# A third head's load, a root, two score products and two weight cuts moved in a stick-breaking attention kernel

## The chip, the cores and the metric

One Trainium2 chip, one core. The metric is device time in microseconds (us) for one execution of the whole program, the median of several runs. The kernel before takes 2539.27 us (three runs, 2537.24 to 2540.8).

## What is computed

A trunk of two layers on a sequence of 1024 tokens with 1024 channels, float32 in and out: a gated MLP mixer, a squared-ReLU MLP, one shared projection to keys and values, stick-breaking attention with 16 heads of 64 channels, an output projection, and a second squared-ReLU MLP. The change lies in the attention:

```python
q = (h @ b_w_q[j]).reshape(B, S, N_HEADS, HEAD_DIM)
q = _rmsnorm(q, q_norm_g[j]).transpose(0, 2, 1, 3)
# per block of 128 queries, for keys s < t only:
z = einsum("bhtd,bhsd->bhts", qb, kb) * HEAD_DIM ** -0.5
log_beta = log_sigmoid(z)
log_keep = where(causal, log_sigmoid(-z), 0.0)
between = cumsum(log_keep, axis=3, reverse=True) - log_keep
weights = where(causal, exp(log_beta + between), 0.0)
out = einsum("bhts,bhsd->bhtd", weights, vb)
...
x = x + g1 * (out @ b_w_out[j])
```

## The kernel before

Each engine runs its own hand-written instruction list, and semaphores tie the lists together. An engine takes its instructions strictly in order, so an instruction that waits holds back everything behind it. SyncE (SP) issues all the DMAs.

The token axis is stored reversed, so a strip b of a head (128 queries) has S - 128 b keys: eight strips of 1024, 896, ... 128 columns. One strip goes through four engines: TensorE makes the scores in pieces of up to 512 columns (lines 2980 and 2981, two matmuls a piece, the key's upper and lower part), ScalarE takes the sigmoid in place in PSUM (1541), VectorE runs the scan that gives the running product (2384), and GpSimd takes differences of it, which are the weights A (1037). Strips 0 to 3 have two pieces and strips 4 to 7 one, so a head has STEPS = 12 pieces. TensorE's list for one head is `phase`, twelve steps s. In each, beside a piece of this head's scores, it transposes blocks of the weights of the pair of heads before (`turn`, 3000; up to four 128x128 transposes, number n = 12 par + s), and in every fourth step it multiplies transposed weights with the values (`weigh`, 3015, eight matmuls). ScalarE's `phase` copies each transposed group out of PSUM (`at_copy`, 1552) and, at the step that ends a strip, takes its sigmoid (`sig`); VectorE's `phase` runs the scan at the same step (`stick`). par is 0 for the first head of a pair and 1 for the second.

Waits that matter here. The scores of strip 2 reuse PSUM banks of strip 0, so step 4 (s = 4) waits until the scan of strip 0 is done, s = 6 (strip 3) for the scan of strip 1 and s = 8 (strip 4) for the scan of strip 2 (FREED_BY). Step 0 of a head waits for that head's Q and K in SBUF. `turn` n waits until all copies but the last two before it are done (at_kept). `weigh` waits for the values VH and for copies; the first of all also waits for the last query unit's root (kq_sqrt).

Ahead of the loop over pairs stands a handover. The 16 units of the K and Q projections (c = 0 to 15) are made by TensorE, and heads 0 and 1 are scored early between them (`early`, 2943 and 2944; z_full counts their pieces). Each finished unit needs a square (KSQ), a column sum per head (`head_sums`, 2901, sixteen matmuls of 2 columns), a root on ScalarE (`kq_root`, 1493), a reciprocal and a scale on VectorE (`kq_inverse`, 2309 and 2320, into RQ), and a store of KOUT to memory by SP (`kq_store`, 912, two DMAs). The column sums of the last unit, 15, follow the first two score pieces of head 2 on TensorE; its root is put into ScalarE's list of head 2 behind step 3, and its reciprocal and scale into VectorE's at the same place. Head 2 is loaded by `load_qk(Count(1), 0)` (895 to 897, three DMAs into QK) in SP's list. Unit 15's PSUM is given back by `q_lo(15)` (2335), on which TensorE's first `turn` waits.

At the end, the last pair (heads 14 and 15) is only turned and weighed, in two more phases (h.c = 16 and 17). In them ScalarE and VectorE split the first tiles of the output projection's weights into an upper part (`cut_hi`, 414) and a lower part (`cut_lo`, 418); SP loads tile T_O + 2 once tile T_O has been split, then T_O + 3, then half of X.

Of the kernel before, what the change touches and what calls it, by code (L numbers as in the profile page):

```python
# [15 lines left out]
KT = D // P  # L16
# [6 lines left out]
HEADS = 16  # L23
# [29 lines left out]
T_O = T_Q + D // P  # L53
# [150 lines left out]
def build(nc, xT, cT, wt, modw, crow, modb, ng, vg, qkg, spw, spb, out):  # L204
    with ExitStack() as ctx:
# [210 lines left out]
        def cut_lo(dve, n):  # L416
            dve.wait_ge(sem["w_hi"], tiles_cut(n).v)
            dve.tensor_tensor(ring_view(W_LO, n), raw_view(n), ring_view(W_HI, n).bitcast(F32),  # L418
                              ALU.subtract).then_inc(sem["w_lo"], 1)
# [120 lines left out]
        def _(sp):  # L540
# [350 lines left out]
            def load_qk(j, par):  # L891

                dst = QK[:, par].bitcast(F32)
                r = slice(HD * par, HD * par + HD)
                sp.dma_start(dst[0:HD], QKD[j.v, r, 0:3]).then_inc(sem[f"qk_in{par}"], 16)
                sp.dma_start(dst[HD:P, 0:2], QKD[j.v, r, 0:2]).then_inc(sem[f"qk_in{par}"], 16)
                sp.dma_start(dst[HD:P, 2:3], QKD[j.v, r, 3:4]).then_inc(sem[f"qk_in{par}"], 16)


            def kq_store(c):  # L900
                kind, j, out_of, done = c // KT, c % KT, KOUT[c % 2][:].bitcast(F32), sem[f"kq_out{c % 2}"]
                if kind == 0:
                    sp.wait_ge(sem["kq_lo"], c + 1)
                else:
                    sp.wait_ge(sem["acc_free"], freed(U_K + c))
                for b in range(2):
                    if c in HALF_UNITS:
                        j0, half = HALF_UNITS[c]
                        sp.dma_start(QKD[j0 + b, :, 2 * kind:2 * kind + 2, half_of(half)],
                                     out_of[:, :, half_of(b)]).then_inc(done, 16)  # L910
                    else:
                        sp.dma_start(QKD[j, :, 2 * kind + b, :], out_of[:, b, :]).then_inc(done, 16)

            for c in range(2 * KT + 1):
                if c == KT + 3:
                    kq_store(c - 1)
                for n in KQ_LOADS.get(c, ()):
                    if T_K + n > T_KV_V + 12:
                        load_raw(sp, Count(T_K + n))
                if 2 <= c < KT + 2:  # L920
                    kq_store(c - 2)
                if c > KT and c != KT + 3:
                    kq_store(c - 1)
                if c == 2 * KT - 1:
                    sp.wait_ge(sem["kq_out1"], 32 * 6)
                    sp.wait_ge(sem["z_full"], STEPS)
                    load_qk(Count(1), 0)
                if c == KT + 3:

                    sp.wait_ge(sem["kq_out0"], 32 * 6)  # L930
                    sp.wait_ge(sem["x_saved"], 16 * KT)
                    sp.wait_ge(sem["t_done"], 16 * 4)
                    for par in range(2):
                        load_qk(Count(0), par)
                if c == 2 * KT:

                    for b in range(2):
                        sp.wait_ge(sem[f"vs_out{b}"], 16 * 2 * NCHUNK)
                    sp.wait_ge(sem["acc_full"], U_O)
                    for j in range(2):  # L940
                        load_v(Count(j), j)
# [107 lines left out]
        def _(act):  # L1049
# [510 lines left out]
            def phase(h, par, pair, back, ended, first):  # L1560
                for s in range(STEPS):
                    if back is not None and (par, s) != (0, 0):
                        at_copy(back, STEPS * par + s - 1, first)
                    elif ended is not None and s == 0:
                        at_copy(ended, 2 * STEPS - 1, False)
                    if ended is not None and s == 2:
                        o_cut(ended, 1)
                    if back is not None and (par, s) == (1, 6):
                        o_cut(back, 0)
                    if pair is not None:  # L1570
                        for k in range(KT):
                            if LAST_PIECE[k] == s:
                                sig(h, par, k, pair)
                    if h.c == 2 and s == 3:
                        kq_root(2 * KT - 1)
                        act.wait_ge(sem["kq_rec"], 2 * KT)
                    if h.c >= HEADS and s in (2, 3) and par == 0:
                        cut_hi(act, Count(T_O + s - 2))
                    if h.c >= HEADS and s == 2 and par == 1:
                        cut_hi(act, Count(T_O + 2))  # L1580

# [2 lines left out]
                    phase(pair * 2 + par, par, pair, back, ended if par == 0 else None, first)  # L1584

            act.wait_ge(sem["acc_full"], U_O)
            act.wait_ge(sem["kq_rec"], 2 * KT - 1)
            pair_phases(Count(1), Count(0), None, True)
            with act.Fori(0, 6) as i:
                pair_phases(Count(2, 1, i), Count(1, 1, i), Count(0, 1, i), False)  # L1590
# [36 lines left out]
        def _(dve):  # L1627
# [766 lines left out]
            def phase(h, par, back, ended, first):  # L2394
                for s in range(STEPS):
                    if ended is not None and s == 2:
                        o_cut(ended, 1)
                    if back is not None and (par, s) == (1, 6):
                        o_cut(back, 0)
                    for k in range(KT):  # L2400
                        if LAST_PIECE[k] == s and h.c < HEADS:
                            stick(h, par, k, first)
                    if h.c == 2 and s == 3:
                        kq_inverse(2 * KT - 1)
                    if h.c >= HEADS and s in (3, 4) and par == 0:
                        cut_lo(dve, Count(T_O + s - 3))
                    if h.c >= HEADS and s == 3 and par == 1:
                        cut_lo(dve, Count(T_O + 2))

            def pair_phases(pair, back, ended):  # L2410
                for par in range(2):
                    phase(pair * 2 + par, par, back, ended if par == 0 else None, back is None and par == 0)

            pair_phases(Count(1), Count(0), None)
            with dve.Fori(0, 6) as i:
                pair_phases(Count(2, 1, i), Count(1, 1, i), Count(0, 1, i))
# [44 lines left out]
        def _(pe):  # L2461
# [556 lines left out]
            def phase(h, par, back, b, before, first):  # L3018
                for s in range(STEPS):
                    n = STEPS * par + s  # L3020
                    if back is not None:
                        turn(back, n, b, before is None)
                    if h.c < HEADS and not (first and par == 0 and s < 2):
                        scores(h, par, s, first)
                    if n % 4 == 1 and back is not None:
                        for q in (n // 2 - 2, n // 2 - 1):
                            if q >= 0:
                                weigh(back, q, b)
                            elif before is not None:
                                weigh(before, STEPS + q, 1 - b)  # L3030
# [117 lines left out]
```

## Time and profile before

| | us |
|---|---|
| median of three runs | 2539.27 |
| the profiled execution | 2535.23 |
| its span | 2533.5 |
| TensorE busy (matmuls) | 2478.4, 98% |
| VectorE busy | 1714.7, 68% |
| ScalarE busy | 1046.0, 41% |
| GpSimd busy | 149.4, 6% |
| granted clock of TensorE, mean | 0.999 |

The profile page gives one execution: the span is the time from its first to its last instruction, and the device time holds another 1.7 us around it. Times in rows count from the start of the span. The attention with its handover runs from about 1577 to 1803 us.

### The profile page before, as it was taken

What the parts mean: (1) busy time and instruction counts of PE and PEld (TensorE: products, weight loads), DVE (VectorE), ACT (ScalarE), POOL (GpSimd) and SP (SyncE); (2) the same over time, 40 slices, a digit from 0 to 9 for tenths busy, and PEclk for the clock granted to TensorE, in tenths of its full rate; (3) what the DMA queues carried; (4) which work ended last, traced back from release to release, by engine and by line L of the source; (5) the groups of instructions that cost most, each with busy time, mean ns of one, the idle gap of its engine ahead of it and who ended that gap; (6) DMA issues with size and microseconds to landing.
All of it is one profiled execution on the core that took longest, in us unless ns stands there. A gap on an engine that the chain in (4) does not pass through costs nothing.

```text
span 2533.5 us, 33955 instructions
## 1 busy us (share of the span) xinstructions
PE 2478.4 (98%) x12076; PEld 2024.0 (80%) x12076; DVE 1714.7 (68%) x2150; ACT 1046.0 (41%) x1504; POOL 149.4 (6%) x155
## 2 busy tenths in 40 slices
PE   6999999999999999999999999999999999999999
PEld 4888888888888878888899888666688888888887
DVE  6978766658867656766642454777358787678884
ACT  5554342235554431111311235777435555533321
POOL 0000000000000000000000002566100000000000
PEclk9999999999999999999999999999999999999999
DMA  6334574213444475554143254665313555665333
GB/s 259 129 137 172 191 255 145 100 51 133 151 148 169 146 274 199 183 204 160 50 128 109 90 166 135 145 136 116 133 34 153 171 190 177 225 245 198 130 121 116
DMA packets 152747, 391.13 MB, mean 154 GB/s; under 512 B 13248, under 2 KB 41920, under 8 KB 148800
## 3 DMA queue, kind: packets, MB, share of 16 engines
q1 hardware_dynamic: 152640, 389.69, 45.6%
q8 instruction: 69, 1.13, 0.2%
q14 instruction: 38, 0.31, 0.0%
HBM read 285.83 MB, written 103.81 MB: 154 GB/s over the span
## 4 chain that ended last, share of the span: by engine, by line
PE 85%; DVE 6%; DMA 4%; ACT 3%; issue 1%; SPq 1%; DVEq 0%; ACTq 0%
PE PS L2463 24%; PE PS L2465 24%; PE PS L2464 24%; PE PS L3000 2%; PE PS L3015 2%; DVE KEEP L2384 2%; DMA MODRAW<-in_modw 2%; PE PS L2567 1%; PE PS L2569 1%; PE PS L2568 1%; PE PS L2980 1%; PE PS L2901 1%; PE PS L2981 1%; ACT PS L1541 1%; DMA MOD<-in_modw 1%
## 5 line engine op out<-in xcount | busy, mean ns | idle before, releaser
L2463 PE MATMUL PS<-H_HI,W_HI 128*128 128x512 f32 x700 | 277.0, 396 | 3.3 <-DVE H_LO L1664 2.2
L2465 PE MATMUL PS<-H_HI,W_LO 128*128 128x512 f32 x700 | 272.9, 390 | 0.0
L2464 PE MATMUL PS<-H_LO,W_HI 128*128 128x512 f32 x700 | 272.7, 390 | 0.0
L2463 PE MATMUL PS<-HID_HI,W_HI 128*128 128x512 f32 x640 | 250.9, 392 | 6.0 <-DVE HID_LO L1898 3.9
L414 ACT ACTIVATE W_HI<-RAW 128x1024 fp32r<-128x1024 f32 x90 | 93.9, 1057 | 381.2 <-PE PS L2465 291.1
L2465 PE MATMUL PS<-HID_HI,W_LO 128*128 128x512 f32 x640 | 249.1, 389 | 0.0
L2464 PE MATMUL PS<-HID_LO,W_HI 128*128 128x512 f32 x640 | 249.1, 389 | 0.0
L1720 DVE SCALAR_TENSOR_TENSOR X<-PS,MODV,X 128x1024 f32<-128x1024 f32 x76 | 97.4, 1282 | 126.2 <-PE PS L2465 122.7
L2384 DVE TENSOR_TENSOR_SCAN KEEP<-PS,MASK 128x1024 f32<-128x1024 f32 (+3 forms) x112 | 147.7, 1349 | 47.6 <-ACT PS L1541 38.5
L424 DVE SCALAR_TENSOR_TENSOR MODRAW<-MODRAW,PS 128x1024 f32<-128x1024 f32 x96 | 116.8, 1217 | 64.5 <-DMA MODRAW<-in_modw 64.1
L2463 PEld LDWEIGHTS PS<-H_HI,W_HI 128*128 128x128 f32 x700 | 131.5, 188 | 33.0 <-DVE H_LO L1664 4.3
L2465 PEld LDWEIGHTS PS<-H_HI,W_LO 128*128 128x128 f32 x700 | 131.4, 188 | 28.3
L2464 PEld LDWEIGHTS PS<-H_LO,W_HI 128*128 128x128 f32 x700 | 131.6, 188 | 26.4 <-issue 0.5
L2463 PEld LDWEIGHTS PS<-HID_HI,W_HI 128*128 128x128 f32 x640 | 120.1, 188 | 36.1 <-DVE HID_LO L1898 7.7
L418 DVE TENSOR_TENSOR W_LO<-RAW,W_HI 128x1024 fp32r<-128x1024 f32 x100 | 120.9, 1220 | 40.9 <-ACT W_HI L1265 24.5
L2465 PEld LDWEIGHTS PS<-HID_HI,W_LO 128*128 128x128 f32 x640 | 120.2, 188 | 25.0
L2464 PEld LDWEIGHTS PS<-HID_LO,W_HI 128*128 128x128 f32 x640 | 120.2, 188 | 24.7 <-issue 0.2
L2463 PE MATMUL PS<-B_HI,W_HI 128*128 128x512 f32 x336 | 131.3, 391 | 1.6 <-issue 1.6
L1037 POOL TENSOR_TENSOR A<-KEEP 128x1024 f32<-128x1024 f32 (+3 forms) x112 | 126.5, 1149 | 79.1 <-DVE KEEP L2384 77.9
L2463 PE MATMUL PS<-T_HI,W_HI 128*128 128x512 f32 x336 | 130.9, 390 | 0.0
L2465 PE MATMUL PS<-B_HI,W_LO 128*128 128x512 f32 x336 | 130.8, 389 | 0.0
L2464 PE MATMUL PS<-T_LO,W_HI 128*128 128x512 f32 x336 | 130.7, 389 | 0.0
(274 smaller groups left out, 5815.0 us busy)
## 6 DMA issues: line engine op xcount, KB each, us to landing
RAW<-in_wt SPq DMA_DIRECT2D x184, 512.0 KB, 4.2
MODRAW<-in_modw SPq DMA_DIRECT2D x96, 512.0 KB, 3.5
hid_scratch<-TN SPq DMA_DIRECT2D x66, 256.0 KB, 2.2
HRAW<-hid_scratch SPq DMA_DIRECT2D x8, 2048.0 KB, 9.3
hid_scratch<-SCR SPq DMA_DIRECT2D x60, 256.0 KB, 2.3
B_RAW<-block_scratch SPq DMA_DIRECT2D x15, 1024.0 KB, 7.8
X<-x_scratch SPq DMA_DIRECT2D x6, 2048.0 KB, 9.2
QK<-qk_scratch SPq DMA_DIRECT2D x16, 768.0 KB, 6.3
```

The source lines that it names most:

```text
L414: act.activation(ring_view(W_HI, n), raw_view(n), ACT.Copy).then_inc(sem["w_hi"], 1)
L418: dve.tensor_tensor(ring_view(W_LO, n), raw_view(n), ring_view(W_HI, n).bitcast(F32), ALU.subtract).then_inc(sem["w_lo"], 1)
L424: dve.scalar_tensor_tensor(MODRAW[:], MODRAW[:], 1.0, flat(CROW), ALU.mult, ALU.mult, accum_out=MODA[:, bass.ds(m.v, 1)]).then_inc(sem["mo ...
L1037: pool.tensor_tensor(A[b][:, STRIP[t]:STRIP[t] + w], KEEP[k % 4][:, 0:w], KEEP[k % 4][:, 1:w + 1], ALU.subtract).then_inc(sem["a_ok"], 1)
L1541: act.activation(z, z, ACT.Sigmoid, scale=RQ[:, bass.ds((pair * 2 * KT + 2 * b + par).v, 1)]).then_inc(sem["keep_ok"], 1)
L1720: dve.scalar_tensor_tensor(X[:, k, :], flat(acc(u % 2)), MODV[:, gate + k:gate + k + 1], X[:, k, :], ALU.mult, ALU.add).then_inc(sem["acc_ ...
L2384: dve.tensor_tensor_scan(KEEP[k % 4][:, 1:1 + w], strip_scores(k, w), MASK[:, 0:w], 1.0, ALU.mult, ALU.max).then_inc(sem["scanned"], 1)
L2463: pe.matmul(dst, w_hi, m_hi, start=first, stop=False)
L2464: pe.matmul(dst, w_hi, m_lo, start=False, stop=False)
L2465: return pe.matmul(dst, w_lo, m_hi, start=False, stop=last)
L3000: mm = pe.transpose(PS[:, TURNED[n % 3], m * P:(m + 1) * P], block, IDENT[:])
L3015: pe.matmul(PS[r, 6, 0:w], VH[:, b, j, r], AT[q % 3 * 2 + x][:, 0:w], start=(j == KT - 1), stop=(j == 4 * g)).then_inc(sem["av_done"], 1)
```

## The change

Five moves; no operation is added or dropped.

1. SP: the load of head 2 stands ahead of the two DMAs that store unit 14, where it stood behind them. It still waits for the twelve early pieces of head 0 (z_full) and for earlier stores.
2. ScalarE: the root of unit 15 stands ahead of all strips of head 2, and so ahead of its first copies. The wait for the scale (kq_rec) stays at step 3.
3. VectorE: the reciprocal and scale of unit 15 stand ahead of the strips too.
4. TensorE: in each head the second score piece (s = 1) follows the first directly, ahead of `turn` n = 1 (or 13), where that turn stood between the two.
5. The last pair: tiles T_O and T_O + 1 are split at steps 4 and 6 on ScalarE and 5 and 7 on VectorE, where it was 2 and 3, and 3 and 4.

```diff
@@ SP @@
-                if c > KT and c != KT + 3:
-                    kq_store(c - 1)
                 if c == 2 * KT - 1:
                     sp.wait_ge(sem["kq_out1"], 32 * 6)
                     sp.wait_ge(sem["z_full"], STEPS)
                     load_qk(Count(1), 0)
+                if c > KT and c != KT + 3:
+                    kq_store(c - 1)
@@ ScalarE, phase @@
                     if h.c == 2 and s == 3:
-                        kq_root(2 * KT - 1)
                         act.wait_ge(sem["kq_rec"], 2 * KT)
-                    if h.c >= HEADS and s in (2, 3) and par == 0:
-                        cut_hi(act, Count(T_O + s - 2))
+                    if h.c >= HEADS and s in (4, 6) and par == 0:
+                        cut_hi(act, Count(T_O + s // 2 - 2))
@@ ScalarE, ahead of the pairs @@
             act.wait_ge(sem["acc_full"], U_O)
-            act.wait_ge(sem["kq_rec"], 2 * KT - 1)
+            kq_root(2 * KT - 1)
             pair_phases(Count(1), Count(0), None, True)
@@ VectorE, phase and ahead of the pairs @@
-                    if h.c == 2 and s == 3:
-                        kq_inverse(2 * KT - 1)
-                    if h.c >= HEADS and s in (3, 4) and par == 0:
-                        cut_lo(dve, Count(T_O + s - 3))
+                    if h.c >= HEADS and s in (5, 7) and par == 0:
+                        cut_lo(dve, Count(T_O + s // 2 - 2))
+            kq_inverse(2 * KT - 1)
             pair_phases(Count(1), Count(0), None)
@@ TensorE, phase @@
-                    if h.c < HEADS and not (first and par == 0 and s < 2):
+                    if h.c < HEADS and not (first and par == 0 and s < 2) and s != 1:
                         scores(h, par, s, first)
+                        if s == 0:
+                            scores(h, par, 1, first)
```

## Rows read from the trace of the kernel before

**Rows 1.** TensorE in order of time at the handover: start, us, line, count, wait.
```profile
1578.58 0.47 PE L2980 MATMUL PS<-QK 128*128 128x512 f32 x1 [1.27 <-DMA QK<-qk_scratch]
...
1579.58 1.84 PE L2901 MATMUL PS<-BLK,KSQ 128*128 128x2 f32 x16
1581.28 2.71 PE L3000 MATMUL PS<-IDENT,A_E 128*128 128x128 f32 x12
...
1586.36 0.50 PE L2980 MATMUL PS<-QK 128*128 128x512 f32 x1 [0.24 <-DVE KEEP L2384]
...
1588.50 1.08 PE L3015 MATMUL PS<-AT,VH 128*64 128x512 f32 x4 [0.73 <-DMA VH<-v_scratch]
1591.22 1.61 PE L3015 MATMUL PS<-AT,VH 128*64 128x512 f32 x4 [1.65 <-ACT AT L1552]
...
1600.37 0.48 PE L2980 MATMUL PS<-QK 128*128 128x512 f32 x1
```

**Rows 2.** ScalarE in order of time, the same stretch.
```profile
1578.52 1.12 ACT L1502 ACTIVATE KOUTB<-PS,QKG 128x1024 fp32r<-128x1024 f32 x1
1582.40 0.60 ACT L1552 ACTIVATE AT<-PS 128x512 f32<-128x512 f32 x1 [2.76 <-PE PS L3000]
...
1586.71 1.28 ACT L1493 ACT_TABLE_LOAD   x1
1588.01 0.27 ACT L1493 ACTIVATE RK<-PS,EPSC 128x16 f32<-128x16 f32 x1
1590.58 1.08 ACT L1552 ACTIVATE AT<-PS 128x512 f32<-128x512 f32 x2 [2.29 <-DVE RQ L2320]
```

**Rows 3.** VectorE in order of time, the same stretch.
```profile
1579.67 1.28 DVE L2335 SCALAR_TENSOR_TENSOR KOUTB<-PS,QKG,KOUTB 128x1024 fp32r<-128x1024 f32 x1 [1.31 <-ACT KOUTB L1502]
1584.01 2.29 DVE L2384 TENSOR_TENSOR_SCAN KEEP<-PS,MASK 128x1024 f32<-128x1024 f32 x1 [3.05 <-ACT PS L1541]
```

**Rows 4.** SP's DMA issues in order of time (us is the issue alone).
```profile
1549.98 0.81 SPq L912 DMA_DIRECT2D qk_scratch<-KOUTB  x2
...
1569.63 0.60 SPq L897 DMA_DIRECT2D QK<-qk_scratch  x1
...
1587.44 0.60 SPq L897 DMA_DIRECT2D QK<-qk_scratch  x1
```

**Rows 5.** DMA view from 1587.3 to 1588: issue, KB, us from issue to landing.
```profile
QK<-qk_scratch SPq DMA_DIRECT2D x1, 256.0 KB, 10.2
```

**Rows 6.** Windows: us, busy PE, PEld, DVE, ACT, POOL; granted clock, DMA share, GB/s.
```profile
1592.00:1594.50 2.50, 2.50 (x8) 1.47 (x7) 0.62 (x1) 2.49 (x4) 0.00 (x0) 0.50 0.96 211
```

**Rows 7.** TensorE in order of time in one loop pair and the start of another.
```profile
1642.29 0.60 PE L3000 MATMUL PS<-IDENT,A 128*128 128x128 f32 x4
1642.64 0.48 PE L2980 MATMUL PS<-QK 128*128 128x512 f32 x1
...
1647.06 0.50 PE L2980 MATMUL PS<-QK 128*128 128x512 f32 x1 [0.63 <-DVE KEEP L2384]
...
1648.39 1.94 PE L3015 MATMUL PS<-AT,VH 128*64 128x512 f32 x8
...
1656.79 0.48 PE L2980 MATMUL PS<-QK 128*128 128x512 f32 x1
...
1666.12 0.50 PE L2980 MATMUL PS<-QK 128*128 128x512 f32 x1 [0.32 <-DVE KEEP L2384]
```

**Rows 8.** TensorE's waits from 1611 to 1783: total us, times, longest.
```profile
PE PS L2980 <- DVE KEEP L2384: 7.7, 18, 0.6
```

**Rows 9.** ScalarE in order of time, first head of the pair of rows 7.
```profile
1643.51 1.09 ACT L1541 ACTIVATE PS<-PS,RQ 128x1024 f32<-128x1024 f32 x1 [0.52 <-PE PS L2981]
```

**Rows 10.** VectorE in order of time, second head of the same pair.
```profile
1662.24 3.82 DVE L2384 TENSOR_TENSOR_SCAN KEEP<-PS,MASK 128x896 f32<-128x896 f32 x2 [0.45 <-ACT PS L1541]
```

**Rows 11.** TensorE in order of time, last pair.
```profile
1787.91 0.66 PE L3000 MATMUL PS<-IDENT,A 128*128 128x128 f32 x4 [1.16 <-ACT AT L1552]
```

**Rows 12.** ScalarE in order of time, last pair.
```profile
1786.31 1.06 ACT L414 ACTIVATE W_HI<-RAW 128x1024 fp32r<-128x1024 f32 x1 [0.36 <-DMA RAW<-in_wt]
```

## The prediction

> **What bounds the kernel now.** The page comes first: TensorE is busy 98% of the span, so only time in which TensorE waits, or runs at half clock, can be won by moving work. Then I read TensorE in order of time through the attention and look for bracketed waits; for each I read the list of the engine named in it, to see what that engine was doing just before. Three places come out.
>
> The handover to head 2 [rows 1]. The reader is to see three waits: 1.27 us for the load of head 2, 0.73 us for the values, 1.65 us for a copy by ScalarE. ScalarE's rows say why the copy was late [rows 2]: behind the root it sat idle 2.29 us for VectorE's scale. The twelve transposes at 1581.28 take 2.71 us, twice the pace of four in 0.60 in [rows 7]: half clock. After the second stretch of idling the clock is 0.50 again [rows 6].
>
> The loop over pairs. From 1611 to 1783 TensorE waits 18 times for a scan, three times in each of six pairs, 7.7 us in all [rows 8]: once 0.63 us at step 4 of the first head, and twice some 0.32 us in the second head, at step 4 and at step 8 [rows 7].
>
> The last pair: one wait of 1.16 us for a copy [rows 11], while ScalarE was splitting weights that had only just landed [rows 12].
>
> **The load of head 2.** It is issued at 1569.63 behind unit 14's stores [rows 4]. The last condition ahead of it is then the store of unit 13, issued at 1549.98 and 0.81 long (the early pieces of head 0 are complete at about the same time), so it goes at about 1551; its three issues end by 1554 and even with the 10.2 us of the slowest landing of rows 5 it is in SBUF by 1564, 13 us ahead of its use. The 1.27 us wait goes. What is late next: the column sums need the square of unit 15, which ends about when ScalarE's next operation starts, 1578.52 [rows 2], so they start near 1578.65, not 1579.58, and last 1.70 (1581.28 less 1579.58) to 1580.35. The first turn then waits for unit 15's PSUM, given back when VectorE ends at 1579.67 + 1.28 = 1580.95 [rows 3], so it starts at 1581.05, not 1581.28. Of 1.27 us 0.23 is left. The stores of unit 14, now behind the load on SP, wait for a result of 1566 as before and lose nothing; those of unit 15, the values and head 3 stay where they are.
>
> **The root and the scale.** ScalarE is free at 1578.52 + 1.12 = 1579.64. The square-root table takes 1.28 us, to 1580.92, and the root 0.27, to 1581.2 [rows 2]: all before the first copy, which moves from 1582.40 to about 1582.15. What costs is the way back: the table of the sigmoid, 1.28 us, now stands between that copy and the first sigmoid, so everything of strip 0 comes 1.28 - 0.23 = 1.05 us later. The scan of strip 0 goes from 1584.01 to 1585.06 and ends 2.29 later at 1587.35 [rows 3]; step 4 of head 2 goes from 1586.36 to 1587.41. TensorE was free for the first weigh at 1588.50 - 0.73 = 1587.77 [rows 1], now 1588.82, by when the values have landed (they released it at 1588.50). Its copies are no longer held: after the first sigmoid (about 1585.0) come two copies of some 0.55, a sigmoid of about 1.0 and a third copy, to about 1587.7. So all eight matmuls run from 1588.82, and the stalls of 0.73 and 1.65 and the half clock from 1591.7 to 1595 are gone. In the loop, from such a weigh to the first scores of the next head is 1656.79 - 1648.39 = 8.40 us [rows 7]. That puts head 3 at 1597.22 against 1600.37 [rows 1], a gain of 3.15. But head 3's last DMA, issued at 1587.44 and landing 10.2 us later [rows 4, 5], arrives at 1597.64, and nothing in the change makes it earlier. The handover gives **1600.37 - 1597.7 = 2.7 us**; the load of head 3 becomes the wait.
>
> The reciprocal and scale stand in idle time of VectorE (3.05 us ahead of its first scan) and cost nothing; if that cover were gone they would cost the 0.4 or so that two such small operations take.
>
> The Trainium skill speaks against this move. ScalarE: Activation LUTs, section What ACT_TABLE_LOAD costs, says that a switch of tables takes 1.28 us for the load and about 1.38 us of draining besides. The row shows 1.28 us with the root starting 0.02 us behind it [rows 2], so this trace has no such drain; as an estimate with the page's figure, the first switch would use up the 0.95 us that ScalarE has left before the copy and 0.4 more, the second would cost all its 1.4, and strip 0 would come 1.8 us later still.
>
> **Two scores in a row.** Step 1's scores start where turn 1 started: 1642.29, not 1642.64, 0.35 us earlier [rows 7]. Sigmoid and scan of strip 0 follow, since ScalarE then sits idle 0.52 us for those very scores [rows 9], and the wait at step 4 shrinks from 0.63 by 0.35. Behind the moved turn are its own copy and the turns that wait for copies. Copy 1 stands behind the sigmoid in ScalarE's list, so it ends near 1643.51 + 1.09 + 0.54 = 1645.1, and turn 4, which waits for it, starts at 1647.06 - 0.63 - 0.60 = 1645.8: 0.7 us of slack, and both move together. In the second head the turn has two transposes, not four, so the scores move by about half, 0.18 us, but step 8 there waits for the scan of strip 2, which runs back to back behind that of strip 1 (3.82 us for both from 1662.24, started by ScalarE on step 3's scores [rows 10]; step 8 starts at 1666.12, just behind them). Step 3 does not move, so step 8 does not, and nothing is won. Sum: **6 pairs x 0.35 = 2.1 us**. Bounds: 0 if another operation sets strip 0's sigmoid, 6 x (0.35 + 0.18) = 3.2 if the second head gains too.
>
> **The later splits.** ScalarE's copy of turn 2 no longer stands behind the split at 1786.31, of 1.06 us, and its wait for data [rows 12]. It can run as soon as the turn is over, at about 1785.9 to 1786.4, and turn 5 starts behind turn 4 at 1786.6 instead of 1787.91 [rows 11]: **1.3 us**. The splits stand behind copies 3 and 5, when TensorE has a weigh of 1.9 us to do; copy 6 may hold turn 9 by 0.1. On SP the loads of tiles 2 and 3 and of half of X move 0.7 to 1.2 us later; tile 2 is split in the next phase, the rest in the output projection. No row prices that delay, so I take nothing for it and bound the part by 0.8 and 1.4.
>
> **Sum:** 2.7 + 2.1 + 1.3 = 6.1 us of the profiled 2535.23, to 2529.1. The median of the runs is 4.0 us above the profiled execution; on it I get 2533.2, rounded to **2533.3 us**.
>
> **Rivals.**
>
> *The clock falls in the new gap.* TensorE now idles from about 1583.7 (with its transposes at full clock) or 1585 (at half) to 1587.4 with one turn of 0.45 us in between. Before, the stretch from 1587.77 to 1591.22 with 1.08 us of work in it [rows 1] was followed by a clock of 0.50 [rows 6]; the new one has less work but is shorter. If it falls, the weigh of 1.94 us [rows 7] takes about 3.6, head 3 comes 1.7 us later than 1597.2, at 1598.9, behind its load: the handover gives 1.5, the total 4.9, 2534.4 us. The Trainium skill (TensorE: Matmul & The Clock Gate, section What's actually happening) says the gate halves the clock after idling and gives it back after sustained work, with a phase that differs between runs; by that rule this rival comes and goes from run to run.
>
> *More than counted.* The second heads gain too, or the loop's residual 0.28 us at step 4 goes: up to 1.1 us more, 2532.2 us.
>
> *The reorder does nothing.* ScalarE's queue, not the scores, sets strip 0's sigmoid: the copies ahead of it end only 0.52 us before it [rows 9], and the move takes 0.35 of that. If they slip, the 2.1 us go: 4.0 left, 2535.3 us.
>
> *A table load holds ScalarE longer* when the next operation stands right behind it, say as long again, 1.28 us each. Root to copy leaves 1581.2 to 1582.15 as cover, so strip 0 comes 1.28 + 0.33 = 1.6 us later still: the handover gives 3.15 - 1.6 = 1.5, the total 4.9, 2534.4 us. The page's rule above is of this kind; the row at 1588.01 [rows 2] speaks against it.
>
> *Slower.* The delayed turn 1 holds ScalarE's copies: each is needed two turns on. From the point where copy 1 ends more than 0.7 us later than it does now, each of 13 heads loses what exceeds it; at 0.6 us more it is 7.8 us against the 6.1 won, 2541 us. Copy 1 stands behind the sigmoid, not behind the turn, which speaks against it.
>
> **Chances.** Forecast 0.44; clock falls 0.24; more than counted 0.12; reorder does nothing 0.09; longer table load 0.05; slower 0.03; other 0.03. A measurement here can tell about 0.2%, 5.1 us, from no change, so 2534.2 is the line: the forecast (range 2532.4 to 2534.2 of its own) lies beyond it, the clock case just short of it. With a third of the chance of the clock and table cases and some of the forecast's crossing the line either way for the spread of the runs: faster 0.58, same 0.39, slower 0.03. The range, from the second heads gaining to the reorder doing nothing, with a us each way for the runs' own spread of 3.6: 2530.8 to 2536.8.
>
> **What would show it.** Right: no wait of TensorE for head 2's load; ScalarE with two table loads around one root ahead of its first sigmoid, the second right behind a copy; step 4 of head 2 near 1587.4; eight weigh matmuls in one piece; a wait of some 0.5 us at head 3 for its load; six waits of about 0.28 us where 0.63 stood, and the twelve of 0.32 with their places swapped but the same sum at step 8; no wait at turn 5 of the last pair. Wrong: a clock of 0.50 around 1588 to 1591; head pairs that take as long as before; a new wait at turn 3 or 4 of a head, or at the third split.

## The result and the profile after

The changed kernel takes 2527.86 us (median of six runs, 2526.85 to 2528.76) against 2537.99 us before (six runs), a ratio of 0.9958 with a 95% interval of 0.9948 to 0.9968: 10.1 us less, or 8.1 to 13.2. The forecast was 6.1 us less, to 2533.3, and its range ended at 2530.8. So the sign was right and the size was not. Of the 5.4 us between forecast and result, 1.3 is that the median of before is 2537.99 over six runs and was 2539.27 over the three that the forecast stood on; the other 4.0 is the size of the gain. The profiled execution of after has a span of 2525.1 us, 8.4 under that of before.

The page of after, parts 1 and 4 (the engines, and the chain that ended last by engine):

```profile
PE 2479.3 (98%) x12076; PEld 2026.4 (80%) x12076; DVE 1713.1 (68%) x2150; ACT 1045.1 (41%) x1504; POOL 148.7 (6%) x155
...
PE 88%; DVE 5%; ACT 2%; DMA 2%; issue 2%; SPq 0%; POOL 0%; DVEq 0%; ACTq 0%; POOLq 0%
```

In before the chain by engine was:

```profile
PE 85%; DVE 6%; DMA 4%; ACT 3%; issue 1%; SPq 1%; DVEq 0%; ACTq 0%
```

The busy times are within 2 us of those of before, since no operation was added; what went is idle time of TensorE, and with it the share of DVE, ACT and DMA in the chain.

The handover in the trace of after, TensorE in order of time (line 2978 is 2980 of before, 2899 is 2901, 2998 is 3000, 3013 is 3015), against [rows 1]:

```profile
1576.40 0.45 PE L2978 MATMUL PS<-QK 128*128 128x512 f32 x1
...
1577.94 1.95 PE L2899 MATMUL PS<-BLK,KSQ 128*128 128x2 f32 x16 [0.41 <-ACT KSQ L1487]
1580.26 2.68 PE L2998 MATMUL PS<-IDENT,A_E 128*128 128x128 f32 x12 [0.38 <-DVE KOUTB L2334]
...
1586.79 0.50 PE L2978 MATMUL PS<-QK 128*128 128x512 f32 x1 [1.16 <-DVE KEEP L2383]
...
1588.13 1.94 PE L3013 MATMUL PS<-AT,VH 128*64 128x512 f32 x8
...
1596.36 0.41 PE L2998 MATMUL PS<-IDENT,A_E 128*128 128x128 f32 x2
1596.78 0.50 PE L2978 MATMUL PS<-QK 128*128 128x512 f32 x1
```

The wait for head 2's load is gone, and the two that were said to be next, for the square and for unit 15's PSUM, stand there (0.41 and 0.38 us). The eight weigh matmuls run in one piece. The twelve transposes still take 2.68 us, at a granted clock of 0.54, so the clock falls at this place in the changed kernel too. Head 3's first score stands 0.42 us behind the start of the last two transposes, where it stood 0.16 behind them in before (1600.37 less 1600.21), so about 0.26 us of waiting is left there.

This trace is 0.74 us ahead of before's already at 1577, where nothing of the change has run; that shift is the projections' own spread from one execution to the next (ten traces, this one among them, of kernels with the same projections lie from 1576.2 to 1578.2 there, later ones from 1575.4 to 1580.1). With it taken off, the forecast had the first turn at 1580.31, step 4 at 1586.67, the weigh at 1588.08 and head 3 at 1596.96; they came at 1580.26, 1586.79, 1588.13 and 1596.78.

ScalarE there, against [rows 2]:

```profile
1579.96 1.28 ACT L1493 ACT_TABLE_LOAD   x1 [1.07 <-issue]
1581.25 0.27 ACT L1493 ACTIVATE RK<-PS,EPSC 128x16 f32<-128x16 f32 x1
1581.42 0.59 ACT L1552 ACTIVATE AT<-PS 128x512 f32<-128x512 f32 x1
1582.03 1.28 ACT L1541 ACT_TABLE_LOAD   x1
1583.32 1.09 ACT L1541 ACTIVATE PS<-PS,RQ 128x1024 f32<-128x1024 f32 x1
```

The first table load did not use the idle time: it stood behind the wait for the column sums (1.07 us idle), and the root ended just as the first copy could start. It cost nothing, but the 0.95 us of cover that the forecast saw was not there.

The loop: one step 4 in a first head and the two scans in a second head of after, TensorE and then VectorE, against [rows 7, 10]:

```profile
1642.44 0.50 PE L2978 MATMUL PS<-QK 128*128 128x512 f32 x1 [0.20 <-DVE KEEP L2383]
```

```profile
1629.78 3.67 DVE L2383 TENSOR_TENSOR_SCAN KEEP<-PS,MASK 128x896 f32<-128x896 f32 x2 [0.67 <-ACT PS L1541]
```

The wait of 0.63 us is 0.20 now, not 0.28, and the two scans of the second head take 3.67 us together, not 3.82. TensorE's waits in the stretch that answers to [rows 8] (1605 to 1776):

```profile
PE PS L2978 <- DVE KEEP L2383: 2.4, 13, 0.2
```

7.7 us have become 2.4, but the pairs are 3.3 us shorter and not 5.3. The view lists waits above some 0.15 us only, and six of the old eighteen have shrunk to about 0.10; besides, step 6 of the second heads now comes 0.55 us after the transposes ahead of it (1659.65 less 1659.10), where it came after 0.34 (1664.33 less 1663.99), without a bracket. So the length of the stage is the measure here, and not the sum of the listed waits. In the last pair (against [rows 11, 12]) TensorE goes through turns 2 to 5 without a wait, and the splits stand between later copies:

```profile
1778.26 2.00 PE L2998 MATMUL PS<-IDENT,A 128*128 128x128 f32 x16
```

```profile
1779.93 1.06 ACT L414 ACTIVATE W_HI<-RAW 128x1024 fp32r<-128x1024 f32 x1
```

**Stages.** To compare kernels whose projections end at different times, each trace is cut at the same instructions of TensorE: the last early score, the first turn, head 3's first score, the first turn of the loop, the first turn of the last pair, and the first matmul of the output projection. In us:

| | to first turn | to head 3 | head 3 | six pairs | last pair | rest |
|---|---|---|---|---|---|---|
| before | 4.25 | 19.09 | 12.63 | 170.05 | 19.80 | 730.65 |
| after | 3.97 | 16.52 | 12.60 | 166.72 | 18.49 | 730.51 |

Stage by stage after is 0.28, 2.57, 0.03, 3.33, 1.31 and 0.14 us shorter, 7.7 in all, and with the 0.74 of the start that makes the 8.4 of the spans. The forecast had 0.23 and 2.5 for the first two, 2.1 for the pairs and 1.3 for the last pair.

### The profile page after: what moved, and what is told of

Its sections match the earlier page's. It is cut to its first block, busy times and chain, and to the rows that moved or that the text cites. A ratio compares the mean times of both kernels' runs of the same rounds, so it can differ in the third digit from the quotient of the medians.

```text
span 2525.1 us, 33954 instructions
## 1 busy us (share of the span) xinstructions
PE 2479.3 (98%) x12076; PEld 2026.4 (80%) x12076; DVE 1713.1 (68%) x2150; ACT 1045.1 (41%) x1504; POOL 148.7 (6%) x155
## 3 DMA queue, kind: packets, MB, share of 16 engines
q8 instruction: 69, 1.13, 0.2%
## 4 chain that ended last, share of the span: by engine, by line
PE 88%; DVE 5%; ACT 2%; DMA 2%; issue 2%; SPq 0%; POOL 0%; DVEq 0%; ACTq 0%; POOLq 0%
PE PS L2461 25%; PE PS L2462 25%; PE PS L2463 25%; PE PS L3013 2%; PE PS L2998 2%; PE PS L2565 1%; PE PS L2566 1%; PE PS L2567 1%; DVE KEEP L2383 1%; PE PS L2978 1%; PE PS L2899 1%; PE PS L2979 1%; DMA MOD<-in_modw 1%; DVE T_RAW L1822 1%; DVE T_LO L1827 1%
## 5 line engine op out<-in xcount | busy, mean ns | idle before, releaser
L2462 PE MATMUL PS<-B_LO,W_HI 128*128 128x512 f32 x336 | 130.8, 389 | 0.0
L2463 PE MATMUL PS<-T_HI,W_LO 128*128 128x512 f32 x336 | 130.7, 389 | 0.0
```

The lines of the kernel that those rows point to most:

```text
L2462: pe.matmul(dst, w_hi, m_lo, start=False, stop=False)
L2463: return pe.matmul(dst, w_lo, m_hi, start=False, stop=last)
```

## The experiments

Fifteen runs in four lots, each lot on one chip beside its own runs of the kernel before (medians 2537.76, 2538.02, 2538.17 and 2539.11 us). Two of them, the first heads alone and the second heads alone, have a single execution each, so only their traces count.

**The kernel before, traced again.** No edit.

> The kernel before, unchanged. The medians of six runs each differ by 10.1 us, the spans of the two profiled executions by 8.4. Theory A (the profiled execution of before was a lucky one): a second trace of it has a span of 2535 to 2537 us and shows more half clock or longer waits at the handover than the first. Theory B (the device time holds something that the span doesn't): the span is again near 2533.5, and the timed median near 2538.

Median 2538.37 us, ratio 1.0003 (0.9994 to 1.0012), span 2537.7. Its stages: 5.88, 19.38, 12.66, 170.05, 20.99, 730.58. TensorE, ScalarE in the last pair, and a window over the column sums:

```profile
1580.08 0.47 PE L2980 MATMUL PS<-QK 128*128 128x512 f32 x1 [1.64 <-DMA QK<-qk_scratch]
...
1581.08 3.11 PE L2901 MATMUL PS<-BLK,KSQ 128*128 128x2 f32 x16
```

```profile
1792.04 1.06 ACT L414 ACTIVATE W_HI<-RAW 128x1024 fp32r<-128x1024 f32 x1 [1.13 <-DMA RAW<-in_wt]
```

```profile
1581.10:1584.00 2.90, 2.90 (x17) 2.90 (x16) 0.98 (x1) 0.00 (x0) 0.00 (x0) 0.55 0.38 150
```

This is the finding that the forecast lacked. In this execution the wait for head 2's load is 0.37 us longer, and the sixteen column sums behind the wait take 3.11 us instead of 1.84, at a granted clock of 0.55. In the last pair the second tile lands 1.13 us after ScalarE wants it. Theory A holds, though the span is 0.7 us above the 2537 that it named: the first trace was a good execution at exactly the two places where the kernel waits for a transfer.

**The load alone.**

```diff
-                if c > KT and c != KT + 3:
-                    kq_store(c - 1)
                 if c == 2 * KT - 1:
                     ...
                     load_qk(Count(1), 0)
+                if c > KT and c != KT + 3:
+                    kq_store(c - 1)
```

> Only the load of head 2 moved ahead of unit 14's stores. From the last early scores to the first turn the kernel before took 4.25, 5.88, 5.60 and 5.11 us in four traces (its column sums 1.84 to 3.11 us, at partly half clock), after took 3.97. Theory A (the late load costs its wait and, behind it, a fallen clock during the column sums): 4.0 us in this stage, sums of about 1.9 us, total 1 to 1.5 us less than before. Theory B (the prediction's: only the part of the wait that the unit's square and PSUM do not cover): 0.2 to 0.3 us less.

Median 2536.53, ratio 0.9996 (0.9986 to 1.0005). The stage took 3.98 us:

```profile
1578.77 1.95 PE L2901 MATMUL PS<-BLK,KSQ 128*128 128x2 f32 x16 [0.41 <-ACT KSQ L1487]
1581.09 2.45 PE L3000 MATMUL PS<-IDENT,A_E 128*128 128x128 f32 x12 [0.38 <-DVE KOUTB L2335]
```

Seven traces with the late load have 4.25, 5.88, 4.93, 5.60, 5.11, 4.68 and 5.49 us here, 5.13 on average; after, this one and five later ones without it have 3.97 or 3.98. The load is worth 1.2 us on average and 0.3 in the execution with the shortest wait; theory A. The average is 0.9 us above the first trace's 4.25: the waits are 1.55 us on average and not 1.27, which is 0.3 of it, and the sums 2.45 us and not 1.84, which is 0.6. So two thirds of what the forecast missed here is the fallen clock in the sums. The timed ratio alone could not tell that from nothing.

**Filling the wait.** Work is added: seven matmuls whose result is overwritten.

```diff
+            for m in range(7):
+                pe.matmul(PS[:, 0, :], W_HI[:, m, 3 * P:4 * P], H_HI[:, m, half_of(1)], start=True, stop=True)
             scores(Count(2), 0, 0, True)
             scores(Count(2), 0, 1, True)
             head_sums(2 * KT - 1)
```

> The kernel before with seven throwaway matmuls of 512 columns (about 1.6 us) put on TensorE ahead of head 2's first scores, where it waits for the load; their result is overwritten by these scores. Theory A (it is the idle time ahead of the column sums that lets the clock fall in them): the wait of 1.3 to 1.8 us is filled, the sixteen column sums take 1.9 us or less in every case, the stage 4.3 us, and the total falls by about 1 us though work was added. Theory B (the sums' own small load on the engine drops the clock): sums of 2.1 to 3.1 us as before, total unchanged.

Median 2535.35 against 2538.02, ratio 0.9993 (0.9984 to 1.0002). TensorE, and windows over the sums and the turns:

```profile
1576.35 1.81 PE L3038 MATMUL PS<-H_HI,W_HI 128*128 128x512 f32 x7
...
1579.01 1.84 PE L2901 MATMUL PS<-BLK,KSQ 128*128 128x2 f32 x16
1580.71 1.51 PE L3000 MATMUL PS<-IDENT,A_E 128*128 128x128 f32 x12
```

```profile
1579.00:1580.70 1.70, 1.70 (x17) 1.69 (x16) 1.17 (x1) 0.00 (x0) 0.08 (x3) 1.00 0.00 0
1580.70:1583.00 2.30, 2.30 (x21) 2.17 (x21) 0.00 (x0) 1.54 (x3) 0.00 (x0) 1.00 0.91 338
```

The clock stays at 1.00 through the sums and the twelve transposes, which take 1.51 us where they took 2.71. The stage is 4.47 us (4.3 expected) and the next 18.12, against 19.2 on average. So the sums alone (again 1.84 us) do not bring the clock down; with idling around them it falls, and a short wait then costs more than itself. Theory A, though the wait for the load is not the only idling that counts. Where that wait is gone, in after and in the load alone, the sums take 1.95 us, but 0.41 and 0.38 us of idling still stand ahead of them and behind them, and the twelve transposes still run at half clock for all or most of their time (2.68 and 2.45 us). The filling took these two gaps away as well, so which of the gaps it is was not separated. The Trainium skill (TensorE: Matmul & The Clock Gate, section What's actually happening) says that the gate halves the clock when the engine has been idle, and this trace agrees: 1.00 with the gaps filled. In time the filled kernel is 1.8 us shorter by the ratio and 2.7 by the medians, but the interval reaches 1.0002, so the time is not shown; the trace is.

**The root and the scale alone.**

```diff
-                        kq_root(2 * KT - 1)
...
-            act.wait_ge(sem["kq_rec"], 2 * KT - 1)
+            kq_root(2 * KT - 1)
             pair_phases(Count(1), Count(0), None, True)
...
-                    if h.c == 2 and s == 3:
-                        kq_inverse(2 * KT - 1)
...
+            kq_inverse(2 * KT - 1)
```

> Only the root and scale of unit 15 moved ahead of head 2. Theory A (parts add up as in the trace of after): first scores of head 3 about 2.6 us earlier relative to the first turn, the wait of 1.27 us for head 2's load stays, total 2.3 to 2.8 us less than before. Theory B (the load and the root only pay together, since with the load late the sigmoid's table comes later too): under 1.5 us.

Median 2535.39, ratio 0.9991 (0.9982 to 1.0). The stage to head 3 took 16.77 us; seven traces with the late root have 19.09, 19.38, 19.03, 19.62, 18.77, 19.08 and 19.53, on average 19.21. The gain of 2.4 us is there with the late load too; theory A, on the stage. The interval of the ratio touches 1.0, and the medians differ by 2.4 us.

**The splits alone.**

```diff
-                    if h.c >= HEADS and s in (2, 3) and par == 0:
-                        cut_hi(act, Count(T_O + s - 2))
+                    if h.c >= HEADS and s in (4, 6) and par == 0:
+                        cut_hi(act, Count(T_O + s // 2 - 2))
```

VectorE's part goes with it, as in the diff of the change.

> Only the weight splits of the last pair moved. Theory A: the wait of 1.16 us ahead of turn 5 goes, the last pair is 1.3 us shorter, and the total 1.3 us less. Theory B (the saved time is given back in the output projection, whose loads start later): nothing in total.

Median 2536.0, ratio 0.9993 (0.9984 to 1.0002), so the time alone does not show it. The last pair took 18.88 us. ScalarE:

```profile
1788.66 1.06 ACT L414 ACTIVATE W_HI<-RAW 128x1024 fp32r<-128x1024 f32 x1
1789.61 1.08 ACT L1552 ACTIVATE AT<-PS 128x512 f32<-128x512 f32 x2
1790.97 1.06 ACT L414 ACTIVATE W_HI<-RAW 128x1024 fp32r<-128x1024 f32 x1 [0.28 <-DMA RAW<-in_wt]
```

Even here the second tile was 0.28 us late, though it is wanted three steps later than before, and the pair is 0.4 us longer than in after (18.49). Eight traces with the early splits have 19.80, 20.99, 21.03, 20.94, 19.85, 20.12, 20.30 and 21.08 us, 20.5 on average, so the later splits are worth 1.3 us in the first pair of traces and 2.0 on average (20.5 less 18.5 in after). The rest of the program is the same, 730.49, so nothing is given back; theory A.

**The two scores alone.** Edit as in the diff of the change, TensorE's part only.

> Only the second score piece moved behind the first. Theory A (both heads of a pair gain): a loop pair takes 27.8 us instead of 28.36, six pairs give 3.3 us in all. Theory B (the prediction's: first heads alone): 28.0 us, 2.1 us in all.

Median 2533.7, ratio 0.9985 (0.9976 to 0.9994). Six pairs took 166.71 us, 27.79 a pair; the theory that both heads gain holds, with 3.34 us.

**First heads alone and second heads alone.**

```diff
-                    if h.c < HEADS and not (first and par == 0 and s < 2):
+                    if h.c < HEADS and not (first and par == 0 and s < 2) and not (s == 1 and par == X):
                         scores(h, par, s, first)
+                        if s == 0 and par == X:
+                            scores(h, par, 1, first)
```

with X = 0 and X = 1.

> Two scores in a row in the first head of each pair alone. Theory A (first heads 0.35 us, second heads 0.2): a loop pair takes 28.34 - 0.35 = 27.99 us. Theory B (a second head gains only because the first one did, or the reverse): 27.79 or 28.34.

> Two scores in a row in the second head of each pair alone. Theory A: a loop pair takes 28.34 - 0.20 = 28.14 us, and the scans of strips 1 and 2 together take 3.67 us, not 3.82, since the sigmoid of strip 2 ends before the scan of strip 1 does. Theory B (the prediction's: step 8 is tied to step 3, nothing is won): 28.34.

Six pairs took 167.38 and 169.33 us, 0.45 and 0.12 us less a pair; together 0.57, and both at once gave 0.56. So they are independent, which is what theory A says, but neither has the size that it names: 27.90 us a pair in the one lies between the theories' 27.99 and 27.79, and 28.22 in the other between 28.14 and 28.34. Six traces with the old order have 170.05 to 170.09 us for the six pairs, so differences of 0.1 us a pair are real. From first score to first score a head pair takes 15.07 + 13.27 us before, 14.62 + 13.28 in the one, 15.07 + 13.16 in the other.

The first head gains 0.45 and not 0.35, and TensorE's rows of the first kernel show why:

```profile
1642.78 0.48 PE L2980 MATMUL PS<-QK 128*128 128x512 f32 x1
1643.10 0.39 PE L2981 MATMUL PS<-QK 128*128 128x512 f32 x1
1643.33 0.39 PE L2980 MATMUL PS<-QK 128*128 128x512 f32 x1
1643.56 0.39 PE L2981 MATMUL PS<-QK 128*128 128x512 f32 x1
```

A score that follows transposes starts its partner after 0.32 us, one that follows a score after 0.23. So the second piece is done 0.35 + 0.09 = 0.44 us earlier, and step 4 follows it. In the second head three rows count: the scans of strips 1 and 2 in the second kernel (VectorE), then the sigmoid of strip 2 (ScalarE) in before, where the scans start at 1662.24 [rows 10], and in the second kernel.

```profile
1634.93 3.67 DVE L2384 TENSOR_TENSOR_SCAN KEEP<-PS,MASK 128x896 f32<-128x896 f32 x2 [0.67 <-ACT PS L1541]
```

```profile
1663.39 0.88 ACT L1541 ACTIVATE PS<-PS,RQ 128x768 f32<-128x768 f32 x1 [0.50 <-PE PS L2981]
```

```profile
1635.87 0.88 ACT L1541 ACTIVATE PS<-PS,RQ 128x768 f32<-128x768 f32 x1 [0.28 <-PE PS L2981]
```

3.67 us as expected, and 0.15 less than in before and in the other kernel (3.81): with step 4 earlier the sigmoid of strip 2 is over before the scan of strip 1 is, and the two scans run closer together. The scan of strip 1 alone takes 2.03 us; the sigmoid ends 2.03 us after that scan's start in before and 1.82 us after it here. The link to step 3 is real, but it was not the only one at step 8. Step 3 itself comes 0.05 us earlier too (3.65 us after the head's first score instead of 3.70), so step 8 gains some 0.2 us:

```profile
1661.30 0.50 PE L2978 MATMUL PS<-QK 128*128 128x512 f32 x1 [0.18 <-DVE KEEP L2383]
```

That is after, where the head starts at 1652.19, so step 8 comes after 9.11 us; in before it came after 9.33 (1666.12 less 1656.79). Some 0.07 us of it is lost again at the next head's first score, which leaves 0.12; why is open. So theory A's account holds in both, with 0.45 and 0.12 for its 0.35 and 0.20.

**What bounds the changed kernel at the handover.** Four kernels on top of it. Transfers (what is added here is taken out where it stood): the values of pair 0 and head 3's Q and K ahead of unit 15's store on SP.

```diff
+                if c == 2 * KT:
+                    ...
+                    load_v(Count(0), 0)
+                    sp.wait_ge(sem["z_full"], 2 * STEPS)
+                    load_qk(Count(1), 1)
                 if c > KT and c != KT + 3:
                     kq_store(c - 1)
```

> The changed kernel, with SP's order at the end of the projections changed: the values of pair 0 and then head 3's Q and K are loaded as soon as unit 15 is done, ahead of unit 15's store; the values of pair 1 behind it. Theory A (head 3's load is what bounds the handover of the changed kernel, by little): the first scores of head 3 lose their wait of 0.26 us, 16.3 us from the first turn to head 3 instead of 16.52, total within 0.5 us of the changed kernel. Theory B (the transfers bound it by more, as the prediction's cap had it, 0.5 us or above): 16.0 us or less.

Median 2528.29. The stage to head 3 took 16.27 us, 0.25 less than after, as theory A had it. That is the 0.26 us of waiting at head 3, and the score stands 0.16 us behind the last transposes again.

Tables: a small root ahead of the last root's wait, and head 2's first sigmoid ahead of the first copy.

```diff
+            load_root(1)
             kq_root(2 * KT - 1)
...
+                    if first and (par, s) == (0, 1):
+                        sig(h, par, 0, pair)
```

> The changed kernel, with a small square root put ahead of the last root's wait on ScalarE, so that the table is loaded while TensorE makes the sums, and with head 2's first sigmoid ahead of the first copy. Theory A (in the changed kernel the table load stood behind the wait for the sums, and transfers are what is late next): step 4 of head 2 comes about 1.3 us earlier after the first turn (5.2 instead of 6.53), but the first weigh waits for its values and head 3 for its load, and only 0.3 to 0.5 us are won. Theory B (the chain of tables alone bounds the handover): 1.3 us less in all.

Median 2529.24. The stage took 17.28 us, 0.76 more than after, and TensorE says why:

```profile
1586.86 0.50 PE L2980 MATMUL PS<-QK 128*128 128x512 f32 x1 [0.33 <-DVE KEEP L2385]
...
1589.98 1.94 PE L3015 MATMUL PS<-AT,VH 128*64 128x512 f32 x8 [1.71 <-DMA VH<-v_scratch]
```

Step 4 came 5.08 us after the first turn instead of 6.53, a little earlier than expected, and all of it went into a wait of 1.71 us for the values. That the stage was longer, and not 0.3 to 0.5 shorter, was missed by both theories: the values took 7.3 us to land here, where they took 6.5 in before and after. Why they took longer is open.

Both.

> Both together. Theory A (two limits stand behind one another): 1.3 to 1.6 us less than the changed kernel from unit 15 to head 3, more than the sum of the two alone. Theory B (they are independent, or a third limit stands behind both): the sum of the two, under 0.8 us.

Median 2526.77 beside 2528.29 for the transfers alone and 2529.24 for the tables alone, and the stage is 14.83 us:

```profile
1587.42 0.50 PE L2982 MATMUL PS<-QK 128*128 128x512 f32 x1 [0.36 <-DVE KEEP L2387]
...
1588.76 1.94 PE L3017 MATMUL PS<-AT,VH 128*64 128x512 f32 x8
```

1.7 us less than after, where the two alone give 0.25 and less than nothing: two limits one behind the other, theory A, with slightly more than its 1.3 to 1.6.

And TensorE's wait for unit 15's PSUM behind the first three turns:

```diff
                         turn(back, n, b, before is None)
+                    if first and par == 0 and s == 2:
+                        pe.wait_ge(sem["acc_free"], freed(U_O - 1))
```

> As before, and TensorE's wait for unit 15's PSUM put behind the first three transposed groups, which do not write there. The wait of 0.38 us ahead of the first turn goes and the engine idles less ahead of the turns. Theory A (what follows is bound by the sigmoid and scan of strip 0): head 3 no earlier than in the kernel with both. Theory B (the earlier turns let the copies and the clock come earlier): up to 0.4 us less.

Median 2526.05. The wait went (3.46 us to the first turn, not 3.97), but the stage to head 3 took 16.48 us instead of 14.83: the clock was 0.50 over step 4. Theory A had head 3 no earlier, but not for this reason; neither had the clock in it.

```profile
1582.50:1586.00 3.50, 3.33 (x13) 2.93 (x14) 2.45 (x2) 2.63 (x6) 1.42 (x1) 0.50 0.97 206
```

**Again on one chip.** After, the kernel with both, and the one with the earlier turns.

> The changed kernel again. Theory A (its gain is above the forecast also because the executions of before vary with their landings and these do not): a second trace has the same stages within 0.3 us (3.97 us to the first turn, 16.5 to head 3, 18.5 in the last pair), and the timed median is 9 to 10 us below before. Theory B (the first trace of after was as lucky as that of before): 0.5 us more in at least one stage, and a median less than 8.5 us below.

> The kernel with transfers and tables reordered again, beside the changed kernel on one chip. Theory A (the 1.7 us of the trace are real): its median is 1 to 2 us under that of the changed kernel. Theory B (they are taken back by varying landings): within 0.7 us.

> The kernel with the earlier turns again. Its first trace had a clock of 0.50 from 1582.5 to 1586, over step 4 of head 2, and 1.7 us more to head 3 than the kernel without the earlier turns. Theory A (the fall comes in some executions only): this trace shows step 4 at full clock and 14.8 to 15.3 us from the first turn to head 3. Theory B (the earlier turns bring it about each time): clock 0.50 again there, 16 us or more.

Medians 2529.63, 2527.30 and 2526.35 beside 2539.11 us for before; ratios 0.9960 (0.9946 to 0.9973), 0.9955 (0.9942 to 0.9969) and 0.9949 (0.9935 to 0.9962). The stages of after are 3.98 us to the first turn and 18.49 in the last pair, as in its first trace, but 17.03 to head 3, 0.5 more. TensorE at head 3:

```profile
1600.11 0.50 PE L2978 MATMUL PS<-QK 128*128 128x512 f32 x1 [0.51 <-DMA QK<-qk_scratch]
```

So the load of head 3 is indeed what bounds the handover of the changed kernel, and its landing varies: without the wait the stage is 16.27 us, as with the transfers moved, and the wait adds 0.26 in the one trace of after and 0.76 in the other. So neither theory on after holds in full: one stage is 0.5 us longer, as B had it, and the median is 9.5 us below before, as A had it. The kernel with both repeats its 14.82 us and lies 2.3 us under after in the median, more than theory A's 1 to 2; the intervals of the ratios overlap, so the traces show the gain and the times only agree with it. The kernel with the earlier turns has its slow step 4 again:

```profile
1587.00:1590.00 3.00, 2.62 (x11) 2.53 (x12) 2.14 (x1) 2.12 (x4) 0.72 (x1) 0.50 1.01 216
```

Its stage to head 3 is 16.76 us. Both traces of this order show the fall, as theory B had it, so it is probably the rule there. The medians do not show a loss for it: they lie 0.7 and 1.0 us under those of the kernel with both, within the spread of either, and why they do is open.

## Why the forecast was wrong in size

**The load of head 2: mis-sized.** The term was 0.23 us, "Of 1.27 us 0.23 is left". In the trace it was read from, 0.28 is what it gave. Over seven traces it is 1.2. The step that failed is that one execution's wait was taken for the kernel's wait, and that the column sums behind it were taken at their 1.7 us whatever happened ahead of them. Of the 0.9 us missed, 0.3 is a longer wait and 0.6 is sums at half clock. The rows held a warning: twelve transposes at half clock right behind the sums [rows 1] (2.71 us against 1.51 at full clock; "twice the pace of four in 0.60" overstates it, twelve at that pace are 1.8). The forecast saw the fallen clock there but put no price on it. These twelve did not gain: they take 2.68 us in after.

**The root and the scale: right.** The forecast for head 3 was 2.7 us earlier, with the first 0.23 in it; the two stages gave 0.28 and 2.57 in the first trace of after. Step 4 and the weigh came within 0.12 us of where they were put. The wait that takes the place of the old ones is head 3's load, as forecast, 0.51 us where it shows as a wait. Wrong was where the first table load stands: it waited behind the sums. That cost nothing against the forecast, because the first copy was ready no earlier, and hiding it alone won nothing, because transfers come next. The Trainium skill's 1.38 us of draining behind a table load (ScalarE: Activation LUTs, section What ACT_TABLE_LOAD costs) showed at the handover in no trace: in after the root starts 0.01 us behind the load, the sigmoid 0.01 us behind its own.

**Two scores in a row: the mechanism right, the size short.** The term was "6 pairs x 0.35 = 2.1 us" and it measured 3.34. Of the difference of 0.21 us a pair (0.56 less 0.35), 0.09 is the change of kind between transposes and scores, which the moved turn also saved and which was not counted, and 0.12 is the second heads, where "Step 3 does not move, so step 8 does not, and nothing is won" failed. That line of the forecast tied step 8 to one chain of two; the scan of strip 2 also waits for its own sigmoid, and the two ended together. The upper bound for this part, 3.2 us, was 0.15 short of the 3.34.

**The later splits: the mechanism right, the size that of one trace.** 1.3 us forecast, 1.31 in the pair of first traces, 2.0 on average, because the second tile lands up to 1.1 us late in other executions and held the copies behind it.

**The sum.** The averages of the stages give 1.2 + 2.4 + 3.3 + 2.0 = 8.9 us, where the forecast had 0.2 + 2.5 + 2.1 + 1.3. Timed were 10.1 us, with an interval that begins at 8.1, and 9.5 the second time. The last 0.6 to 1.2 us are not settled; the projections ahead of the change spread by 2 us and more from one execution to the next, so it may be no more than that. The range was too narrow for the same reason as the sum: its lower end took only the second heads and the runs' spread into account, and took the profiled execution's waits as fixed while it stood 2.8 us under the median of its own kernel.

**The rivals.** The fallen clock over step 4 did not come in either trace of after, but it came twice in a kernel that moved one more wait, so it was close. "More than counted" was the right rival for the loop: it allowed 1.1 us more, and 1.24 came, from both heads (0.12 and 0.10 us a pair of its 0.18 and 0.28). It had nothing of the 1.6 us that came on top from the two loads, of head 2 and of the second weight tile. The reorder did something, and the pairs got shorter in both heads, so no delayed copy cost what it won: slower was not near. No table load held ScalarE longer than its 1.28 us.

## What to carry to other kernels

When a wait is on a transfer, read it in more than one execution before pricing its removal: here it was worth 0.3 us in the profiled one and 1.2 on average, and the profiled one had the shortest wait of seven. Price a stall of TensorE together with what runs behind it, because the clock may fall in that work: of the 1.2 us here 0.6 was that. And when a step's start is tied to one releaser, look at how late the others are: a few hundredths of a microsecond behind is a tie, and moving one of them shows.

## What was not expected of the hardware

- The clock can fall inside light work that follows idling: sixteen matmuls of 2 columns took 1.84 (twice), 2.14, 2.40, 2.85, 2.97 and 3.11 us in seven traces behind a wait of 1.3 to 1.8 us, and 1.84 at a clock of 1.00 when the wait was filled with work that nobody needed. With the wait gone and two gaps of 0.4 us left they took 1.95, and the twelve transposes behind them were still at half clock (2.68).
- A 128x512 score matmul behind 128x128 transposes is followed by the next after 0.32 us, behind another score after 0.23.
- Two scans of VectorE, 896 and 768 columns, take 3.82 us when the second one's input comes as the first ends, and 3.67 when it was there before.
